# Reordering queue and engine programs of a hybrid mixer layer: weight loads behind a DRAM round trip, activations moved, a top-k search moved

## The chip, the cores and the metric

The kernel runs on one core of a Trainium2 chip. The metric is the device time of one execution in microseconds. A profiled execution also has a span, from its first to its last instruction; the device time is a little longer than the span.

## What is computed

Two blocks run one after the other on 256 tokens of width 1024, in fp32. The first block prepends 16 meta tokens (272 tokens in all) and has two layers; the change lies in the mixer of these two layers and nowhere else. The second block is untouched.

```python
for l in range(2):                                   # first block
    n = rms_norm(h, norm_mix[l])
    proj = n @ w_in[l]                               # aq ak av az aa ab bq bk bv iq ik iw
    # branch a: gated delta rule in chunks; a triangular solve per chunk
    q, k, v = silu(causal_conv(aq, ak, av)); q, k = l2_norm(q), l2_norm(k)
    lhs = eye + strict(beta * (k @ k.T) * decay)     # unit lower triangular
    sol = triangular_solve(lhs, [v * beta, k * beta * exp(gcum)])
    o_a = rms_norm(scan of the chunks) * silu(az)
    # branch b: sparse attention, the top 64 keys of each query by an index score
    score = sum_over_8_heads(relu(iq @ ik.T) * iw)
    sel = top_k(score, 64); o_b = softmax over meta keys and sel
    gates = sigmoid(n @ w_gate[l] + b_gate[l])
    h = h + (gates[0] * (o_a @ w_branch_a) + gates[1] * (o_b @ w_branch_b)) @ w_out[l]
    h = h + conv_gated_mlp(rms_norm(h, norm_ffn[l]))
# second block: dilated attention with a short convolution, then retention, each with a gated MLP
```

## The kernel before

**Weights in panels.** Every large product reads its weights in panels of 8 x 128 rows by 256 columns (1 MB). Panel (m, s) has a number m and a slot s of 0 or 1. Each goes the same way. `load` (SyncE's DMA queue, L521) brings it into `stage[s]` as two DMAs of 512 KB. `split_hi` (ScalarE, L529) copies it, rounded, into `wH[s]` as two instructions. `split_lo` (VectorE, L538) writes the remainder into `wL[s]`, again as two. `multiply` (TensorE, L551, L554, L559) first does the products with `wH`, then those with `wL`. There is one buffer for each slot, so `load` of a panel waits until `split_lo` of the panel one number lower in the same slot is done.

**Order.** The order on each engine is written out by hand, and each engine takes its instructions in that order; SyncE's queue waits in its own program before it issues. Semaphores join the engines. `at`, `full` and `read` compute the counts that are waited for. The small products of the mixer go to four PSUM banks `aux` in turn by the list `JOBS`; a bank is used again when the reader of its last product has counted up. So TensorE's first `sbq` product needs the bank of `ix10`, which ScalarE's `index_relu(1)` empties.

**The panels around the change.** In layer l, panels 0 to 6 are those of `w_in`. Panel 3 holds the index queries, panel 4 the gate z of branch a, slot 0 of panel 5 the narrow rest (80 columns), panel 6 the attention queries. Panels 7 to 10 are those of `w_gate`: `gate(i, s)` in SyncE's program is `load` of panel (7 + i, s). On ScalarE `w_in(i, ...)` for a slot first does `split_hi` of panel (i + 1, slot) and then reads the banks of panel i, so `w_in(6, ..., slots=(1,))` begins with `split_hi` of panel (7, 1), which is what `gate(0, 1)` loads. `gate_hi(i, [s])` is `split_hi` of panel (8 + i, s): `gate_hi(0, [0])` needs what `gate(1, 0)` loads, `gate_hi(0, [1])` what `gate(1, 1)` loads.

**The triangular solve.** VectorE makes the matrices `MT[b]` for the three token blocks (`decays`, `keys_and_queries`). SyncE writes them to DRAM (`kept_off`, L743) and reads their 16 x 16 diagonal blocks back as `U` (L753). VectorE inverts these (`solved`, L2180 to L2203). SyncE writes the inverses out (L758, L760) and reads them back as `X` and `A` (L763, L765). TensorE joins them into larger inverses: `below(4)`, `joined(4)`, `below(5)`, and so on.

**Programs around it.** TensorE's order is: `index_products(0)`, gate panel (7, 0), `index_products(1)`, the `sbq` and `sbk` products of `sq_att`, gate panel (7, 1), `below(4)`, the transposes `kt` and `vt`, `joined(4)`, gate panel (8, 0). VectorE's order is: `keys_and_queries(2)`, `index_scores(0)`, `solved()`, `gate_lo(0, [0])`, `split_lo` of (7, 1), `masked(4)`, `index_scores(1)`.

**Top-k.** `take_eight(n)` runs n rounds of finding the eight greatest scores and striking them out; `biased()` runs the last four rounds and makes `bias`, which `greatest(1)` and `greatest(2)` add to the attention scores. `greatest(1)` empties the bank that TensorE's `state_seen(1)` needs.

Of the kernel before, what the change touches and what calls it, by code (L numbers as in the profile page):

```python
# [235 lines left out]
def build(nc, a, places, out):  # L236
# [3 lines left out]
    with ctx:  # L240
# [4 lines left out]
        lin_read = [ctx.enter_context(nc.semaphore(f"lin_read{i}")) for i in range(4)]  # L245
# [91 lines left out]
        def diagonal(t, b):  # L337

            n = TB[b][1]
            return bass.AP(t, 0, [[META * n + META, 4 * (n // META)], [n, META], [1, META]])  # L340

        def systems(t, b):

            p0 = (64, 0, 32)[b]
            return t[p0:p0 + 4 * (TB[b][1] // META)]
# [127 lines left out]
        def at(name, l, n):  # L473
            return l * PER[name] + n
# [209 lines left out]
        def _(sp):  # L684
# [35 lines left out]
            def layer(l):  # L720
                m0 = l * M_LAYER
                if l == 0:
                    for s in range(2):
                        load(sp, 0, s, whole(w_in, 0, DC, s * PANEL))
                    parameter_rows()
                with sp.Fori(1 if l == 0 else 0, 3) as i:
                    for s in range(2):
                        load(sp, m0 + i, s, whole(w_in, l, DC, i * 512 + s * PANEL))
                for i, col in ((3, C_IQ), (4, 3 * 512)):
                    for s in range(2):  # L730
                        load(sp, m0 + i, s, whole(w_in, l, DC, col + s * PANEL))
                load(sp, m0 + 5, 0, [(k0, k0 + 4, w_in[:, l * DC + k0:l * DC + k0 + 4, C_IK:IN_COLS]) for k0 in (0, 4)], IN_COLS - C_IK)
                sp.dma_start(stage[:, 0, :, IN_COLS - C_IK:NARROW], w_in[:, l * DC:(l + 1) * DC, C_AB:C_AB + 8]).then_inc(sem["ab_in"], 16)
                load(sp, m0 + 5, 1, whole(w_in, l, DC, C_BK))
                for s in range(2):
                    load(sp, m0 + 6, s, whole(w_in, l, DC, C_BQ + s * PANEL))

                def gate(i, s):
                    load(sp, m0 + M_GATE + i, s, whole(w_gate, l, DC, i * 512 + s * PANEL))

                def kept_off(b):
                    sp.wait_ge(*read(f"kk{b}", l))
                    sp.dma_start(by_token(um[b], b), MT[b]).then_inc(sem["mt_out"], 16)  # L743

                gate(0, 0)
                gate(0, 1)
                for b in range(2):
                    kept_off(b)
                gate(1, 0)
                kept_off(2)  # L750
                sp.wait_ge(sem["mt_out"], at("mt_out", l, 48))
                for b in range(3):
                    sp.dma_start(systems(U, b), diagonal(um[b], b)).then_inc(sem["mt_in"], 16)  # L753
                if l == 0:
                    sp.wait_ge(sem["scratch"], 4 * 16)
                sp.wait_ge(sem["solved"], at("solved", l, 1))
                for b in range(3):
                    sp.dma_start(diagonal(za[b], b), systems(B, b)).then_inc(sem["inverse_out"], 16)  # L758
                for b in (1, 2):
                    sp.dma_start(diagonal(zx[b], b), systems(Bt, b)).then_inc(sem["inverse_out"], 16)  # L760
                sp.wait_ge(sem["inverse_out"], at("inverse_out", l, 80))
                for b in (1, 2):
                    sp.dma_start(X[b], by_token(zx[b], b)).then_inc(sem["inverse_in"], 16)  # L763
                for b in (1, 2, 0):
                    sp.dma_start(A[b], by_token(za[b], b)).then_inc(sem["inverse_in"], 16)  # L765
                gate(1, 1)
                with sp.Fori(2, 4) as i:
                    for s in range(2):
                        gate(i, s)
                with sp.Fori(0, 2) as i:  # L770
                    for s in range(2):
                        cols = ds(i * 512 + s * PANEL, PANEL)
                        load(sp, m0 + M_BRANCH + i, s, [(0, 4, w_a[:, ds(l * 4, 4), cols]), (4, 8, w_b[:, ds(l * 4, 4), cols])])
                with sp.Fori(0, 2) as i:
                    for s in range(2):
                        load(sp, m0 + M_OUT + i, s, whole(w_out, l, DC, i * 512 + s * PANEL))
                with sp.Fori(0, 11) as i:
                    for s in range(2):
                        load(sp, m0 + M_UP + i, s, whole(w_up, l, DC, i * PANEL + s * FF))
                with sp.Fori(0, 2) as i:  # L780
                    for p in range(6):
                        k0, n = DOWN_K[p % 3]
                        cols = ds(i * 512 + (p // 3) * PANEL, PANEL)
                        load(sp, m0 + M_DOWN + 3 * i + p // 2, p % 2,
                             [(h, min(h + 4, n), w_down[:, ds(l * FC + k0 + h, min(4, n - h)), cols]) for h in (0, 4)])
# [639 lines left out]
        def _(act):  # L1425
# [55 lines left out]
            def layer(l):  # L1481
# [10 lines left out]
                def w_in(i, to, func=Copy, slots=(0, 1), n=T):  # L1492
                    for s in slots:
                        split_hi(act, m0 + i + 1, s)
                        act.wait_ge(sem["panel_done"], 2 * (m0 + i) + s + 3)
                        for c in range(2):
                            b = 2 * s + c
                            f(to(b), lin[b][:, 0:n].unsqueeze(1), func).then_inc(lin_read[b], 1)

                def group_silu(g):  # L1500
                    act.wait_ge(sem["conv"], at("conv", l, 4 * g + 4))
                    qkv = cT[:, 4 * g:4 * g + 4, :]
                    f(qkv, qkv, Silu).then_inc(sem["silu"], 1)
# [15 lines left out]
                def swapped(to, x):  # L1519
                    for q in range(4):  # L1520
                        p0, p1 = 32 * q, 32 * (q ^ 1)
                        ins = f(to[p0:p0 + 32], x[p1:p1 + 32], Copy)
                    ins.then_inc(sem["swapped"], 1)

                def queries_swapped(s):
                    for b in range(2 * s, 2 * s + 2):
                        act.wait_ge(lin_read[b], r0 + 4)
                    swapped(iq_s[:, 2 * s:2 * s + 2, :], rawT[:, 20 + 2 * s:22 + 2 * s, META:T])

                w_in(3, lambda b: rawT[:, 20 + b:21 + b, META:T], slots=(0,), n=SEQ)  # L1530
                queries_swapped(0)
                w_in(3, lambda b: rawT[:, 20 + b:21 + b, META:T], slots=(1,), n=SEQ)
                act.wait_ge(sem["ab_in"], at("ab_in", l, 16))
                for s in range(2):
                    split_hi(act, m0 + 5, s, n=PANEL if s else NARROW)
                    act.wait_ge(sem["panel_done"], 2 * (m0 + 4) + s + 3)
                    for b in range(2 * s, 2 * s + 2):
                        f(zT[:, b, :], lin[b][:, 0:T], Silu).then_inc(lin_read[b], 1)
                    if s == 0:
                        group_silu(2)  # L1540
                        queries_swapped(1)
                act.preload_act_table_set(EXP_LN)

                def root_log(names, to, scale, h0=0):
# [50 lines left out]
                    act.wait_ge(*read(f"gb{b}", l))  # L1595
                    f(decay[b], decay[b], Exp).then_inc(sem["dec"], 1)

                split_hi(act, m0 + 6, 1)
                decays(0)
                decays(1)  # L1600
                act.wait_ge(sem["att_unit"], at("att_unit", l, 1))
                swapped(ik_s, ikr)
                w_in(6, lambda b: rawT[:, 16 + b:17 + b, :], slots=(0,))
                decays(2)
                w_in(6, lambda b: rawT[:, 16 + b:17 + b, :], slots=(1,))
                f(kdx[:, :, :], kdx[:, :, :], Exp).then_inc(sem["kdx"], 1)
                def gate_hi(i, slots=(0, 1)):
                    for s in slots:
                        split_hi(act, m0 + M_GATE + i + 1, s)
# [28 lines left out]
                            inverse_read(f"T{b}_{level}", A[b])  # L1638

                index_relu(0)  # L1640
                for b in range(4):
                    act.wait_ge(lin_read[b], r0 + 7)
                act.wait_ge(sem["rope"], at("rope", l, 1))
                f(sq_att[:, 0:4, :], rawT[:, 16:20, :], Square)
                f(sq_att[:, 4, :], bkr[:, :], Square).then_inc(sem["sq_att"], 1)
                gate_hi(0, [0])
                index_relu(1)
                root_log([f"sbq{h}" for h in range(4)] + ["sbk"], rnb, 1.0 / P)
# [333 lines left out]
        def _(dve):  # L1982
# [45 lines left out]
            def layer(l):  # L2028
# [344 lines left out]
                    own.done(v.scalar_tensor_tensor(zT[:, :, tok(b)], oA[:, :, tok(b)], pc(K_ANORM), zT[:, :, tok(b)], ALU.mult, ALU.mult))  # L2373

                greatest(0)
                biased()
                state(0)
                inverse_ready(1)
                inverse_ready(2)
                gate_lo(2, [0])  # L2380
                normed(0)
                greatest(1)
                unseen_values(1)
                gate_lo(2, [1])
# [460 lines left out]
```

## Time and profile before

| | |
|---|---|
| Device time, three runs | 1632.76, 1635.6, 1636.71 us (median 1635.6) |
| Profiled execution | 1632.76 us, span 1631.0 us |
| Mean granted clock of TensorE | 0.99 |
| TensorE (PE) busy | 1585.5 us, 97% of the span |
| VectorE (DVE) busy | 1177.9 us, 72% |
| ScalarE (ACT) busy | 904.8 us, 55% |
| GpSimd (POOL) busy | 71.1 us, 4% |
| Read from HBM | 256.70 MB |

Times of rows are microseconds from the start of the span. In the timeline a row gives start, duration, engine, line, operation, output and input, and the count of merged instructions; a bracket at the end is the idle time of the engine before it and what ended that. SPq is SyncE's sequencer, which issues DMAs. Layer 0's mixer lies between about 60 and 250, layer 1's between about 520 and 705.

### The profile page before, as it was taken

What the parts mean: (1) busy time and instruction counts of PE and PEld (TensorE: products, weight loads), DVE (VectorE), ACT (ScalarE), POOL (GpSimd) and SP (SyncE); (2) the same over time, 40 slices, a digit from 0 to 9 for tenths busy, and PEclk for the clock granted to TensorE, in tenths of its full rate; (3) what the DMA queues carried; (4) which work ended last, traced back from release to release, by engine and by line L of the source; (5) the groups of instructions that cost most, each with busy time, mean ns of one, the idle gap of its engine ahead of it and who ended that gap; (6) DMA issues with size and microseconds to landing.
All of it is one profiled execution on the core that took longest, in us unless ns stands there. A gap on an engine that the chain in (4) does not pass through costs nothing.

```text
span 1631.0 us, 34719 instructions
## 1 busy us (share of the span) xinstructions
PE 1585.5 (97%) x12673; PEld 1546.0 (95%) x12673; DVE 1177.9 (72%) x1929; ACT 904.8 (55%) x1419; POOL 71.1 (4%) x62
## 2 busy tenths in 40 slices
PE   8998999999999989999999999999999999999998
PEld 7987989999999878899999989999999999999998
DVE  7777867766559689687666668888756746678863
ACT  5663464655446745656555555665645455566642
POOL 2100001000010101000000000000000000000000
PEclk9998999999999999999999999999999999999999
DMA  6542335555555433265665554566555544546553
GB/s 207 177 143 84 104 94 182 165 170 180 171 174 156 137 97 104 67 207 173 213 196 178 167 181 128 156 197 188 181 182 186 169 134 149 182 151 196 188 184 113
DMA packets 272208, 261.41 MB, mean 160 GB/s; under 512 B 20010, under 2 KB 270534, under 8 KB 272116
## 3 DMA queue, kind: packets, MB, share of 16 engines
q1 hardware_dynamic: 270547, 256.15, 50.5%
q0 software_dynamic: 1376, 3.87, 0.7%
q8 instruction: 61, 1.00, 0.2%
q14 instruction: 32, 0.25, 0.1%
q10 hardware_dynamic: 192, 0.14, 0.0%
HBM read 256.70 MB, written 3.42 MB: 159 GB/s over the span
## 4 chain that ended last, share of the span: by engine, by line
PE 79%; DVE 12%; DMA 3%; issue 3%; ACT 2%; SPq 1%; DVEq 0%; ACTq 0%
PE lin L559 21%; PE lin L551 21%; PE lin L554 21%; PE aux L896 6%; PE lin L896 3%; DVE wL L538 3%; PE lin L605 3%; DVE cT L2070 2%; PE lin L576 1%; DVE nT L2525 1%; DMA um<-MT 1%; DMA stage<-in_w_branch_b 1%; DVE nT L2021 1%; DVE nL L2530 1%; PE lin L636 1%
## 5 line engine op out<-in xcount | busy, mean ns | idle before, releaser
L529 ACT ACTIVATE wH<-stage 128x1024 fp32r<-128x1024 f32 x488 | 493.8, 1049 | 492.6 <-PE lin L554 337.8
L538 DVE TENSOR_TENSOR wL<-stage,wH 128x1024 fp32r<-128x1024 f32 x488 | 580.6, 1232 | 136.6 <-PE lin L559 83.6
L551 PE MATMUL lin<-nH,wH 128*128 128x256 f32 (+2 forms) x2256 | 560.7, 287 | 0.7 <-DVE u L2574 0.3
L554 PE MATMUL lin<-nL,wH 128*128 128x256 f32 (+2 forms) x2256 | 554.9, 285 | 0.0
L551 PEld LDWEIGHTS lin<-nH,wH 128*128 128x128 f32 x2256 | 425.9, 189 | 4.2 <-issue 2.2
L554 PEld LDWEIGHTS lin<-nL,wH 128*128 128x128 f32 x2256 | 426.9, 189 | 1.5 <-issue 1.2
L559 PE MATMUL lin<-nH,wL 128*128 128x256 f32 (+2 forms) x2256 | 298.1, 285 | 9.5 <-DVE wL L538 9.4
L559 PEld LDWEIGHTS lin<-nH,wL 128*128 128x128 f32 x2256 | 283.7, 189 | 10.9 <-DVE wL L538 10.9
L551 PE MATMUL lin<-aH,wH 128*128 128x256 f32 (+1 forms) x704 | 172.3, 284 | 0.0
L554 PE MATMUL lin<-aL,wH 128*128 128x256 f32 (+1 forms) x704 | 172.2, 284 | 0.0
L551 PEld LDWEIGHTS lin<-aH,wH 128*128 128x128 f32 x704 | 132.9, 189 | 0.0
L554 PEld LDWEIGHTS lin<-aL,wH 128*128 128x128 f32 x704 | 132.8, 189 | 0.0
L559 PE MATMUL lin<-aH,wL 128*128 128x256 f32 (+1 forms) x704 | 92.9, 284 | 0.0
L559 PEld LDWEIGHTS lin<-aH,wL 128*128 128x128 f32 x704 | 88.3, 189 | 0.0
L2569 DVE SCALAR_TENSOR_TENSOR u<-lin,par,u 128x255 f32<-128x255 f32 x80 | 35.5, 479 | 36.1 <-ACT u L1831 35.8
L2468 DVE SCALAR_TENSOR_TENSOR u<-lin,parL,u 128x271 f32<-128x271 f32 (+1 forms) x40 | 17.8, 487 | 48.6 <-ACT u L1750 48.6
L2540 DVE TENSOR_TENSOR hT<-hT,lin 128x256 f32 (+1 forms) x32 | 12.0, 418 | 39.6 <-PE lin L559 38.1
L842 POOL TENSOR_TENSOR sq<-sq 128x544 f32<-128x544 f32 (+2 forms) x10 | 16.3, 1627 | 522.5 <-ACT sq L1440 522.4
L896 PE MATMUL lin<-wH,nH 128*128 128x256 f32 x160 | 38.0, 280 | 0.0
L896 PE MATMUL lin<-wH,nL 128*128 128x256 f32 x160 | 37.9, 279 | 0.0
L2574 DVE SCALAR_TENSOR_TENSOR u<-lin,par,u 128x254 f32<-128x254 f32 x80 | 34.5, 472 | 0.0
L1831 ACT ACTIVATE u<-lin,par 128x256 f32<-128x256 f32 x80 | 33.3, 467 | 0.0
(416 smaller groups left out, 2194.3 us busy)
## 6 DMA issues: line engine op xcount, KB each, us to landing
stage<-in_w_up SPq DMA_DIRECT2D x88, 512.0 KB, 4.6
stage<-in_ffn_w_up SPq DMA_DIRECT2D x88, 512.0 KB, 4.3
stage<-in_w_in SPq DMA_DIRECT2D x52, 512.0 KB, 4.7
stage<-in_w_down SPq DMA_DIRECT2D x40, 512.0 KB, 3.6
stage<-in_ffn_w_down SPq DMA_DIRECT2D x40, 512.0 KB, 4.2
stage<-in_w_gate SPq DMA_DIRECT2D x32, 512.0 KB, 4.4
stage<-in_even_w_in SPq DMA_DIRECT2D x24, 512.0 KB, 4.7
stage<-in_w_out SPq DMA_DIRECT2D x16, 512.0 KB, 4.1
```

The source lines that it names most:

```text
L529: nc.scalar.activation(wH[:, s, ks, 0:n], stage[:, s, ks, 0:n], ACT.Copy).then_inc(sem["whi"], 1)
L538: nc.vector.tensor_tensor(wL[:, s, ks, 0:n], stage[:, s, ks, 0:n], wH[:, s, ks, 0:n].bitcast(F32), ALU.subtract).then_inc(sem["wlo"], 1)
L551: mm = nc.tensor.matmul(banks[b][0:rows_, 0:width], wH[:, s, k, cols], xh, start=start and n == 0, stop=False)
L554: mm = nc.tensor.matmul(banks[b][0:rows_, 0:width], wH[:, s, k, cols], xl, start=False, stop=False)
L559: mm = nc.tensor.matmul(banks[b][0:rows_, 0:width], wL[:, s, k, cols], xh, start=False, stop=stop and n == len(ks) - 1)
L605: t = nc.tensor.matmul(lin[b][:, 0:width], w[:, 0, k, cols], term[x], start=first and k == 0, stop=last and k == DC - 1)
L896: return nc.tensor.matmul(o_, l_, r_, start=start, stop=stop)
L1831: f(u2[:, 2 * s + c, :], xg2[:, 2 * s + c, :] if first else lin[2 * s + c][:, 0:SEQ], Copy, scale=par[:, DEPTH + j, ds(t2 + s * FC + 2 * i ...
L2070: ins = v.scalar_tensor_tensor(acc[:, tap:T], raw[:, 0:T - tap], w, acc[:, tap:T], ALU.mult, ALU.add)
L2468: own.done(v.scalar_tensor_tensor(acc, x, w, acc, ALU.mult, ALU.add))
L2569: own.done(v.scalar_tensor_tensor(u2[:, q, 1:SEQ], (xg2[:, q, :] if first else lin[q])[:, 0:SEQ - 1], w, u2[:, q, 1:SEQ], ALU.mult, ALU.add))
L2574: v.scalar_tensor_tensor(u2[:, q, 2:SEQ], (xg2[:, q, :] if first else lin[q])[:, 0:SEQ - 2], w, u2[:, q, 2:SEQ], ALU.mult, ALU.add).then_i ...
```

## The change

There are four edits, each of which runs in both layers.

1. SyncE's queue: `gate(0, 1)` is issued after the reads of `U` instead of before the stores of `MT`. `gate(1, 0)` is issued after the reads of `A` instead of before the third store.
2. ScalarE, early: `group_silu(2)` stands before `queries_swapped(0)`, and `queries_swapped(1)` directly behind the reads of panel 3; both stood behind the first half of panel 4.
3. ScalarE, later: `split_hi` of panel (6, 1) stands behind `swapped(ik_s, ikr)` instead of before `decays(0)`. The squares `sq_att` stand before `index_relu(0)` instead of behind it.
4. VectorE: `biased()` stands behind `normed(0)` instead of directly behind `greatest(0)`.

```diff
--- before.py
+++ after.py
@@ -743,14 +743,12 @@
                     sp.dma_start(by_token(um[b], b), MT[b]).then_inc(sem["mt_out"], 16)
 
                 gate(0, 0)
-                gate(0, 1)
-                for b in range(2):
+                for b in range(3):
                     kept_off(b)
-                gate(1, 0)
-                kept_off(2)
                 sp.wait_ge(sem["mt_out"], at("mt_out", l, 48))
                 for b in range(3):
                     sp.dma_start(systems(U, b), diagonal(um[b], b)).then_inc(sem["mt_in"], 16)
+                gate(0, 1)
                 if l == 0:
                     sp.wait_ge(sem["scratch"], 4 * 16)
                 sp.wait_ge(sem["solved"], at("solved", l, 1))
@@ -763,8 +761,7 @@
                     sp.dma_start(X[b], by_token(zx[b], b)).then_inc(sem["inverse_in"], 16)
                 for b in (1, 2, 0):
                     sp.dma_start(A[b], by_token(za[b], b)).then_inc(sem["inverse_in"], 16)
-                gate(1, 1)
-                with sp.Fori(2, 4) as i:
+                with sp.Fori(1, 4) as i:
                     for s in range(2):
                         gate(i, s)
                 with sp.Fori(0, 2) as i:
@@ -1528,17 +1525,16 @@
                     swapped(iq_s[:, 2 * s:2 * s + 2, :], rawT[:, 20 + 2 * s:22 + 2 * s, META:T])
 
                 w_in(3, lambda b: rawT[:, 20 + b:21 + b, META:T], slots=(0,), n=SEQ)
+                group_silu(2)
                 queries_swapped(0)
                 w_in(3, lambda b: rawT[:, 20 + b:21 + b, META:T], slots=(1,), n=SEQ)
+                queries_swapped(1)
                 act.wait_ge(sem["ab_in"], at("ab_in", l, 16))
                 for s in range(2):
                     split_hi(act, m0 + 5, s, n=PANEL if s else NARROW)
                     act.wait_ge(sem["panel_done"], 2 * (m0 + 4) + s + 3)
                     for b in range(2 * s, 2 * s + 2):
                         f(zT[:, b, :], lin[b][:, 0:T], Silu).then_inc(lin_read[b], 1)
-                    if s == 0:
-                        group_silu(2)
-                        queries_swapped(1)
                 act.preload_act_table_set(EXP_LN)
 
                 def root_log(names, to, scale, h0=0):
@@ -1595,15 +1591,21 @@
                     act.wait_ge(*read(f"gb{b}", l))
                     f(decay[b], decay[b], Exp).then_inc(sem["dec"], 1)
 
-                split_hi(act, m0 + 6, 1)
                 decays(0)
                 decays(1)
                 act.wait_ge(sem["att_unit"], at("att_unit", l, 1))
                 swapped(ik_s, ikr)
+                split_hi(act, m0 + 6, 1)
                 w_in(6, lambda b: rawT[:, 16 + b:17 + b, :], slots=(0,))
                 decays(2)
                 w_in(6, lambda b: rawT[:, 16 + b:17 + b, :], slots=(1,))
                 f(kdx[:, :, :], kdx[:, :, :], Exp).then_inc(sem["kdx"], 1)
+                for b in range(4):
+                    act.wait_ge(lin_read[b], r0 + 7)
+                act.wait_ge(sem["rope"], at("rope", l, 1))
+                f(sq_att[:, 0:4, :], rawT[:, 16:20, :], Square)
+                f(sq_att[:, 4, :], bkr[:, :], Square).then_inc(sem["sq_att"], 1)
+
                 def gate_hi(i, slots=(0, 1)):
                     for s in slots:
                         split_hi(act, m0 + M_GATE + i + 1, s)
@@ -1638,11 +1640,6 @@
                             inverse_read(f"T{b}_{level}", A[b])
 
                 index_relu(0)
-                for b in range(4):
-                    act.wait_ge(lin_read[b], r0 + 7)
-                act.wait_ge(sem["rope"], at("rope", l, 1))
-                f(sq_att[:, 0:4, :], rawT[:, 16:20, :], Square)
-                f(sq_att[:, 4, :], bkr[:, :], Square).then_inc(sem["sq_att"], 1)
                 gate_hi(0, [0])
                 index_relu(1)
                 root_log([f"sbq{h}" for h in range(4)] + ["sbk"], rnb, 1.0 / P)
@@ -2373,12 +2370,12 @@
                     own.done(v.scalar_tensor_tensor(zT[:, :, tok(b)], oA[:, :, tok(b)], pc(K_ANORM), zT[:, :, tok(b)], ALU.mult, ALU.mult))
 
                 greatest(0)
-                biased()
                 state(0)
                 inverse_ready(1)
                 inverse_ready(2)
                 gate_lo(2, [0])
                 normed(0)
+                biased()
                 greatest(1)
                 unseen_values(1)
                 gate_lo(2, [1])
```

## Rows read from the trace of the kernel before

**Rows 1.** The page: busy time by engine, and DMA issues (KB each, us to landing).
```profile
PE 1585.5 (97%) x12673; PEld 1546.0 (95%) x12673; DVE 1177.9 (72%) x1929; ACT 904.8 (55%) x1419; POOL 71.1 (4%) x62
...
stage<-in_w_gate SPq DMA_DIRECT2D x32, 512.0 KB, 4.4
```

**Rows 2.** Timeline of TensorE in layer 0, six places.
```profile
82.31 2.10 PE L559 MATMUL lin<-nH,wL 128*80 128x272 f32 x8 [3.01 <-DVE wL L538]
...
107.84 1.02 PE L896 MATMUL aux<-gtri,c 128*128 128x512 f32 x2
...
127.36 2.56 PE L896 MATMUL aux<-sq_att,c 128*128 128x272 f32 x10
...
144.25 3.78 PE L896 MATMUL aux<-X,ML 128*128 128x128 f32 x16 [2.82 <-DMA A<-za]
...
151.79 1.39 PE L896 MATMUL aux<-Y,A 128*128 128x128 f32 x11
...
194.13 1.42 PE L896 MATMUL aux<-S,cT 128*128 128x128 f32 x8 [1.66 <-DVE Pm L2314]
```

**Rows 3.** Timeline of SyncE's queue in layer 0: issues of DMAs.
```profile
95.49 12.19 SPq L521 DMA_DIRECT2D stage<-in_w_gate  x4
...
117.40 0.37 SPq L743 DMA_DIRECT2D um<-MT  x1
122.25 1.20 SPq L753 DMA_DIRECT2D U<-um  x3
134.38 1.13 SPq L758 DMA_DIRECT2D za<-B  x3
...
140.85 0.98 SPq L521 DMA_DIRECT2D stage<-in_w_gate  x2
```

**Rows 4.** Timeline of ScalarE in layer 0.
```profile
75.49 2.55 ACT L1522 ACTIVATE iq_s<-rawT 32x512 f32<-32x512 f32 x4
...
105.04 1.75 ACT L1522 ACTIVATE ik_s<-ikr 32x272 f32<-32x272 f32 x4 [1.90 <-DVE ikr L2262]
...
113.78 2.01 ACT L529 ACTIVATE wH<-stage 128x1024 fp32r<-128x1024 f32 x2 [1.95 <-PE lin L554]
...
118.66 1.15 ACT L1628 ACTIVATE rl<-aux 128x512 f32<-128x512 f32 x2 [2.08 <-PE aux L896]
119.71 1.11 ACT L1644 ACTIVATE sq_att<-rawT 128x1088 f32<-128x1088 f32 x1
...
126.49 2.06 ACT L1628 ACTIVATE rl<-aux 128x512 f32<-128x512 f32 x4 [1.05 <-PE aux L896]
...
148.00 1.06 ACT L529 ACTIVATE wH<-stage 128x1024 fp32r<-128x1024 f32 x1 [0.24 <-DMA stage<-in_w_gate]
```

**Rows 5.** Timeline of VectorE in layer 0.
```profile
66.20 4.63 DVE L538 TENSOR_TENSOR wL<-stage,wH 128x1024 fp32r<-128x1024 f32 x4
...
104.93 2.35 DVE L538 TENSOR_TENSOR wL<-stage,wH 128x1024 fp32r<-128x1024 f32 x2
...
120.27 0.27 DVE L2212 TENSOR_SCALAR score<-rl,iw 128x128 f32<-128x128 f32 x1
...
126.64 0.17 DVE L2180 TENSOR_SCALAR B<-U 68x8 f32<-68x8 f32 x1 [2.98 <-DMA U<-um]
...
180.97 0.62 DVE L2233 MAX8 m<-work 128x8 f32<-128x128 f32 x2
...
188.80 0.69 DVE L2356 COPY S<-aux 128x512 f32<-128x512 f32 x1 [2.44 <-PE aux L896]
```

**Rows 6.** Timeline of TensorE in layer 1.
```profile
543.38 1.23 PE L559 MATMUL lin<-nH,wL 128*80 128x272 f32 x8 [0.62 <-DVE wL L538]
...
601.63 3.79 PE L896 MATMUL aux<-X,ML 128*128 128x128 f32 x16 [4.14 <-DMA A<-za]
```

**Rows 7.** Timeline of SyncE's queue in layer 1, the third store.
```profile
577.43 0.37 SPq L743 DMA_DIRECT2D um<-MT  x1
```

**Rows 8.** Windows of layer 0: length, busy time by engine, granted clock, DMA share, GB/s.
```profile
135.00:144.00 9.00, 3.99 (x16) 3.67 (x16) 8.51 (x16) 0.00 (x0) 0.00 (x0) 0.60 0.62 162
```

## The prediction, made before the change was run

> **What bounds the kernel now.** I read the page first: TensorE is busy for 97% of the span [rows 1], so the time changes only where its idle gaps grow or shrink. The list of who waited for whom puts almost all of its gaps inside the two mixers; the timeline of TensorE there gives their places [rows 2]. Three matter. At 82.31 it has waited 3.01 us for the low half of the narrow panel (5, 0). At 144.25 it has waited 2.82 us for A, the end of the triangular solve's round trip through DRAM. At 194.13 it has waited 1.66 us for a bank that `greatest(1)` empties. Layer 1 has 0.62 us and 4.14 us at the first two places [rows 6]. Then I read the queue of SyncE [rows 3, 7] and ScalarE and VectorE in order [rows 4, 5], since the edits move work there, and asked of each moved step what stands behind it in its engine's program.
>
> **Edit 1, SyncE: two loads go behind the round trip.** Before, the load of panel (7, 1) is issued by 107.7 and that of (8, 0) ahead of the third store of MT at 117.40 [rows 3]. What they feed is ScalarE's program. `split_hi` of (7, 1) runs at 113.78, and everything of this stage stands behind it: the reads of panel 6's second half, `sq_att`, `index_relu(0)` at 118.66. `split_hi` of (8, 0) stands before `index_relu(1)` at 126.49 [rows 4]. VectorE's `index_scores(0)` needs the first relu and stands before `solved()` [rows 5]. TensorE's `sbq` products at 127.36 need a bank that the second relu empties, and gate panel (7, 1) and `below(4)` stand behind them [rows 2]. So both loads become parts of the chain that they were to stand behind: a first hold before the solve, a second after it. I follow layer 0, on the clock of the trace.
>
> - Third store: 117.40, later by 2.4 for edit 3 (below): 119.8.
> - It lands: now alone in the queue, without a load beside it. Before, with one, 4.85 us [from 117.40 to 122.25, rows 3]. The bound below is 3.0, between that and nothing; I take 3.8: 123.6.
> - Reads of U issued, 1.2 [rows 3], and two issues of the load, 0.8 (those at 140.85 took 0.98 for two): 125.6.
> - The load's second half lands, 4.4 [rows 1]: 130.0. Bounds 3.4 and 6.
> - ScalarE: the second half's split 1.06 [rows 4], reads and a small exponential 0.8 (the time between the end of the split at 115.79 and 116.58, where the idle time before 118.66 begins), `sq_att` now ahead, 1.11 and by its size another 0.4, first relu 0.6 (half of 1.15): 133.9.
> - VectorE: `index_scores(0)` from 120.27 to 123.66, where the idle 2.98 begins, 3.4; the solve from 126.64 until the export at 134.38, 7.7 [rows 3, 5]: 145.0 instead of 134.38.
> - Second hold: from the export to the following load's last split is 148.00 + 1.06 - 134.38 = 14.7 in the old order, where the load (of (8, 1)) stands behind the same five reads of X and A [rows 3, 4]. Now (8, 0) is the first load there. ScalarE comes free at 159.7. Bounds 12.5 and 16.
> - Second relu to the end of the `sbq` and `sbk` products: 126.49 to about 129.6 [rows 2, 4], 3.1; gate panel (7, 1), 48 matmuls at about 0.126 (eight such take 1.23 with the end of the last at the full clock [rows 6]), 6.0: 168.8. With the low clock's share taken apart:
> - Clock. In 135 to 144, around the old waits, the granted clock is 0.60 of full [rows 8], so it has fallen to 1.2 from 2.4 GHz for a good part. TensorE now stands for over 20 us and starts low; I add 2.1 (bounds 0 and 5): 170.9.
>
> `below(4)` starts at 170.9 instead of 144.25, 26.7 late. The old stretch from there to `joined(4)` at 151.79, 7.5 us, was partly at the low clock and waited for ScalarE behind the split at 148.00; now the clock is up and ScalarE free, and I give back 2.0 (bounds 0 and 3). Layer 0: +24.7, with edit 3 in it. In layer 1 the chain from the third store to `below(4)` took 601.63 - 577.43 = 24.2 [rows 6, 7] against 26.85 in layer 0 [rows 2, 3], and the new chain takes the same in both but for 0.3 of narrower panels: +24.7 + 2.65 - 0.3 = +27.0. Edit 1 saves the 2.82 and 4.14 us for A, since `below(4)` now comes long after it; that is in these sums.
>
> The Trainium skill (DMA: Bandwidth & Descriptors, Rules for kernel authors) advises to issue a DMA early and wait for it late; edit 1 does the opposite for two loads whose landing the trace had wholly hidden. The same page's fit (Anatomy of one DMA), about 2.0 us and bytes over 436 GB/s, gives 3.2 us for a load of 512 KB where the row has 4.4 [rows 1]; by it, an estimate, the sum would be about 5 us smaller over both layers.
>
> **Edit 2, ScalarE early.** VectorE waits for the second copies of the queries, done at 78.04 [rows 4], before it turns to the narrow panel, and TensorE waits for that until 82.31. The silu must now wait for the end of the convolution at 66.20 [rows 5]. Then silu 1.1 (the row of `sq_att` has the same shape), copies 2.55, split of (4, 1) 2.0 [rows 4]: 71.9, about 0.8 after TensorE comes to that panel, 8.2 us before the wait for (5, 0) begins at 79.3 (6.0 for a panel, 2.2 for the narrow one's high part). The second copies then end 2 to 3 us earlier. So most of the wait goes, some returns one panel before: -2.5 of 3.0 in layer 0, -0.5 of 0.6 in layer 1. Bounds over both: -3.6 and 0.
>
> **Edit 3, the split of (6, 1).** Moved behind the copies at 105.04, which come 0.6 earlier since `decays(0)` no longer waits for it: they end at 106.2, the first half of the split at 107.3. VectorE's `split_lo` of it, at 104.93 before [rows 5], starts only then and ends 2.4 later than 107.28. Behind it is `keys_and_queries(0)`, which empties the bank TensorE needs at 107.84 [rows 2]. So TensorE loses 2.4, and the third store comes 2.4 later; both are the same delay, counted once above. Bounds 0 and 3. The earlier `sq_att` costs its 1.5 in the chain above; its products were never late.
>
> **Edit 4, top-k.** The last four rounds and the bias run from 180.97 to 186.36 (188.80 less 2.44) [rows 5], covered by TensorE's gate panel; afterwards VectorE is idle 2.44 us and then follows TensorE to `greatest(1)`. Moved behind `normed(0)`, the cover is gone: 5.4 us stand straight before `greatest(1)`, for which TensorE already waits 1.66 [rows 2]. What filled the old place is waiting: nothing there can start earlier, as its inputs come from TensorE. +5.4 per layer, and +1.0 for a longer time at the low clock after a gap of 7 us (bounds 0 and 2).
>
> **Sum.** 24.7 + 27.0 - 2.5 - 0.5 + 2 x 6.4 = 61.5 on the profiled execution's own 1632.76: 1694.3. The median of the three runs is 2.8 higher; I say 1695.
>
> **Rivals.**
> - *Only the first hold costs.* The second load would land in the shadow of the reads of A, and `below(4)` would start 9.9 after the export (144.25 less 134.38): 154.9 and not 170.9. That is 16 less in each layer, less the 2 given back: 1695 - 28 = 1667. Against it: `index_relu(1)` is behind the split in program order, and TensorE needs 9 us of work between it and `below(4)`.
> - *The clock costs more.* If TensorE runs at 1.2 GHz for all the work from the relu to `joined(4)` (15 us) and until 8 us after the top-k gap, instead of the 4 us in each that I count, half of the rest is lost: some 7 per layer, 1709. The window shows a low clock around waits of 3 us, but its mean still holds a part at full [rows 8].
> - The Trainium skill (TensorE: Matmul & The Clock Gate, Part 1: The HAM clock gate) says that the clock has these two levels, falls when TensorE idles and returns under sustained work. The trace's 0.60 agrees; the page speaks for a short low stretch more than for a long one.
> - *It is faster.* The store and the reads of U without loads beside them bring U sooner, the waits for A (2.82 and 4.14) and for (5, 0) (3.63) go, and nothing else moves: 1635.6 - 10.6 = 1625. The point that decides: ScalarE must pass the split of (7, 1) before the first relu is wanted at 118.66. The load can't be issued before the third store at 117.40 has landed, so I see no way.
> - *No change*: the top-k and the holds would have to lie in slack; TensorE has none in these places. About 1635.
>
> **How the numbers follow.** Forecast 0.80; only one hold 0.07; clock 0.08; faster 0.03; no change 0.02. The landings may miss by 2 us at each of four holds, the clock terms by 2 to 3 us per layer, the returns by 3: not all one way, so 1679 to 1711 holds the forecast's own cases and the edge of the clock rival. A change under 0.3% could not be told from none here.
>
> **What would show it.** In the profile after: ScalarE idle for some 13 us before the split of (7, 1), ended by the load; again over 20 us before that of (8, 0); the export near 145; TensorE idle for over 20 us ahead of the products of `sq_att`, and no wait for A. No wait of 3 us at the narrow panel. TensorE waiting about 7 us for Pm before `state_seen(1)`. Wrong would be a load that lands before the third store, or a relu that runs ahead of a split.

## The result, and the profile after

The changed kernel takes 1692.34 us (median of four runs, 1690.02 to 1695.82). The kernel before takes 1636.15 us beside it (four runs, 1632.76 to 1642.19). The ratio is 1.0341, with a 95% interval of 1.0304 to 1.0379: 56 us slower, where 1695 was forecast, 59 above the three runs' median. The profiled execution took 1692.85 us with a span of 1691.0.

TensorE's busy time hardly moved, 1589.6 us against 1585.5 [rows 1], and neither did any other engine's. The profiled span is 60.0 us longer than before; 4.1 of these are TensorE's busy time, the rest is TensorE standing still. The list of who waited for whom gives its waits in layer 0's mixer (total, count, longest):

```profile
PE aux L893 <- ACT rl L1630: 29.0, 2, 25.8
PE aux L893 <- DVE Pm L2311: 7.0, 1, 7.0
PE aux L893 <- DVE MT L2163: 1.9, 1, 1.9
PE lin L551 <- ACT rawT L1495: 1.2, 1, 1.2
```

Each of the four edits has its line: the banks that the relus empty (edit 1), the bank of `greatest(1)` (edit 4), the bank behind the moved split (edit 3), and the late reads of panel 3 (edit 2). No wait for A is left. The timeline of TensorE in layer 0, the counterpart of [rows 2], shows where they lie:

```profile
81.25 1.14 PE L559 MATMUL lin<-nH,wL 128*80 128x272 f32 x8
...
107.73 1.10 PE L893 MATMUL aux<-gtri,c 128*128 128x512 f32 x2 [1.91 <-DVE MT L2163]
...
129.69 1.61 PE L893 MATMUL aux<-ikr,rawT 64*128 64x256 f32 x8 [3.27 <-ACT rl L1630]
157.07 4.87 PE L893 MATMUL aux<-sq_att,c 128*128 128x272 f32 x10 [25.77 <-ACT rl L1630]
...
167.91 1.95 PE L893 MATMUL aux<-X,ML 128*128 128x128 f32 x16
169.69 2.78 PE L1078 MATMUL aux<-c,cT 128*16 128x128 f32 x24
172.31 1.95 PE L893 MATMUL aux<-Y,A 128*128 128x128 f32 x16
...
220.85 2.05 PE L893 MATMUL aux<-S,cT 128*128 128x128 f32 x8 [6.97 <-DVE Pm L2311]
```

`below(4)` stood at 144.25 and now stands at 167.91; `state_seen(1)` went from 194.13 to 220.85. SyncE's queue and ScalarE show how that came (compare [rows 3, 4]). The queue first:

```profile
107.61 10.10 SPq L743 DMA_DIRECT2D um<-MT  x3
119.52 1.19 SPq L750 DMA_DIRECT2D U<-um  x3
120.76 1.04 SPq L521 DMA_DIRECT2D stage<-in_w_gate  x2
140.54 1.18 SPq L756 DMA_DIRECT2D za<-B  x3
```

Then ScalarE, which stands for 13.18 us at the split of (7, 1) and for 23.88 us at that of (8, 0), both ended by the load:

```profile
124.59 1.06 ACT L529 ACTIVATE wH<-stage 128x1024 fp32r<-128x1024 f32 x1 [13.18 <-DMA stage<-in_w_gate]
125.90 1.06 ACT L529 ACTIVATE wH<-stage 128x1024 fp32r<-128x1024 f32 x1 [0.25 <-DMA stage<-in_w_gate]
...
129.06 1.06 ACT L1630 ACTIVATE rl<-aux 128x512 f32<-128x512 f32 x2
154.00 1.06 ACT L529 ACTIVATE wH<-stage 128x1024 fp32r<-128x1024 f32 x1 [23.88 <-DMA stage<-in_w_gate]
155.39 1.06 ACT L529 ACTIVATE wH<-stage 128x1024 fp32r<-128x1024 f32 x1 [0.33 <-DMA stage<-in_w_gate]
156.35 2.04 ACT L1630 ACTIVATE rl<-aux 128x512 f32<-128x512 f32 x4
```

The relus at 156.35 had their inputs long before and waited for nothing but this split; TensorE's 25.77 us end at 157.07, when the first of them has emptied its bank.

The windows around the wait (length, busy times, granted clock, DMA share, GB/s), the counterpart of [rows 8]:

```profile
128.00:157.00 29.00, 1.61 (x8) 1.13 (x8) 14.32 (x46) 4.79 (x8) 0.00 (x0) 0.56 0.39 113
157.00:162.00 5.00, 4.93 (x12) 3.79 (x13) 4.13 (x9) 3.32 (x8) 0.00 (x0) 0.50 0.02 6
162.00:168.00 6.00, 6.00 (x49) 6.00 (x49) 2.94 (x8) 3.71 (x4) 0.00 (x0) 1.00 0.00 0
```

The granted clock is 0.50 (1.2 GHz) for the first 5 us of work after the wait and 1.00 (2.4 GHz) for the gate panel. The products of `sq_att` took 4.87 us there and 2.56 before [rows 2]. In layer 1 the pattern repeats: 23.41 us before the products of `sq_att`, 7.05 us before `state_seen(1)`.

### The profile page after: what moved, and what is told of

Same layout as the page of the kernel before. It is cut to its first block, busy times and chain, and to the rows that moved or that the text cites. A ratio compares the mean times of both kernels' runs of the same rounds, so it can differ in the third digit from the quotient of the medians.

```text
span 1691.0 us, 34747 instructions
## 1 busy us (share of the span) xinstructions
PE 1589.6 (94%) x12673; PEld 1549.4 (92%) x12673; DVE 1178.2 (70%) x1929; ACT 906.7 (54%) x1419; POOL 70.5 (4%) x62
## 4 chain that ended last, share of the span: by engine, by line
PE 77%; DVE 12%; ACT 3%; issue 3%; DMA 3%; SPq 1%; DVEq 0%; ACTq 0%
PE lin L551 20%; PE lin L554 20%; PE lin L559 20%; PE aux L893 6%; PE lin L893 3%; DVE wL L538 3%; PE lin L605 3%; DVE cT L2067 2%; DMA stage<-in_w_gate 1%; PE lin L576 1%; ACT wH L529 1%; DVE nT L2522 1%; PE lin L636 1%; DMA stage<-in_w_branch_b 1%; DVE nT L2018 1%
## 5 line engine op out<-in xcount | busy, mean ns | idle before, releaser
L893 PE MATMUL aux<-sq_att,c 128*128 128x272 f32 x20 | 9.7, 674 | 49.2 <-ACT rl L1630 49.2
L893 PEld LDWEIGHTS aux<-sq_att,c 128*128 128x128 f32 x20 | 6.4, 332 | 52.1 <-issue 50.2
L2465 DVE SCALAR_TENSOR_TENSOR u<-lin,parL,u 128x271 f32<-128x271 f32 (+1 forms) x40 | 17.8, 488 | 50.8 <-ACT u L1747 50.8
```

The lines of the kernel that those rows point to most:

```text
L893: return nc.tensor.matmul(o_, l_, r_, start=start, stop=stop)
L2465: own.done(v.scalar_tensor_tensor(acc, x, w, acc, ALU.mult, ALU.add))
```

## The experiments

All of them start from the kernel before or from the changed one and alter the order of steps only. Ratios are to the kernel before, run on the same chip beside them, with 95% intervals; microseconds are the ratio's part of its median.

### The four edits one by one

**The queue alone.**

```diff
                 gate(0, 0)
-                gate(0, 1)
-                for b in range(2):
+                for b in range(3):
                     kept_off(b)
-                gate(1, 0)
-                kept_off(2)
...
                     sp.dma_start(systems(U, b), diagonal(um[b], b))...
+                gate(0, 1)
...
-                gate(1, 1)
-                with sp.Fori(2, 4) as i:
+                with sp.Fori(1, 4) as i:
```

> Edit 1 alone (SyncE's queue), everything else as before. My theory (both loads become parts of the chain that they feed): +38 to +45 us on before, two thirds of the whole change and more; TensorE idle over 20 us before the products of sq_att in each layer. If only the first hold cost anything, it would be about +12 us. If the queue edit only brought U sooner, it would be 0 to -5 us.

Measured 1676.79 us, ratio 1.0246 (1.023 to 1.0261): +40 us. The waits of TensorE in layer 0:

```profile
PE aux L893 <- ACT rl L1625: 26.8, 2, 24.9
PE lin L559 <- DVE wL L538: 3.1, 1, 3.1
```

Nearly the same wait as in the whole change (24.9 us here, 25.8 there), and the old 3.1 us at the narrow panel, which edit 2 is not there to remove. The queue makes about seven tenths of the loss.

**The early silu and copies alone.**

```diff
                 w_in(3, ..., slots=(0,), n=SEQ)
+                group_silu(2)
                 queries_swapped(0)
                 w_in(3, ..., slots=(1,), n=SEQ)
+                queries_swapped(1)
...
-                    if s == 0:
-                        group_silu(2)
-                        queries_swapped(1)
```

> Edit 2 alone (silu and query copies earlier). My theory: the 3.01 us wait for the narrow panel in layer 0 and the 0.62 us in layer 1 go, a wait of about 1 us for the split and reads before panel (4, 1) comes: -2 to -3 us in the profile, at the edge of what the runs can tell. Rival, the delayed split gives all of it back: 0.

Measured 1634.23 us, ratio 0.998 (0.9969 to 0.999): -3 us. It is the one edit that gains. In its profile the stretch from the start of panel (4, 0) to the first product of the head squares, read from the timelines, went from 19.11 to 16.53 us in layer 0 and from 15.88 to 15.42 in layer 1. Layer 0 keeps 1.3 us of new waiting one panel earlier:

```profile
PE lin L551 <- ACT rawT L1498: 1.3, 1, 1.3
```

**The split of (6, 1) alone**, behind `swapped(ik_s, ikr)`; `sq_att` stays where it was.

```diff
-                split_hi(act, m0 + 6, 1)
                 decays(0)
                 decays(1)
                 act.wait_ge(sem["att_unit"], at("att_unit", l, 1))
                 swapped(ik_s, ikr)
+                split_hi(act, m0 + 6, 1)
```

> First part of edit 3 alone (split of (6, 1) behind the ik copies; sq_att stays). My theory: VectorE's low half of that panel ends 2.3 us later, TensorE waits 1.9 to 2.4 us for the bank before gb2, in each layer, and the third store of MT comes as much later: +4 us. Rival, the earlier decays(0) gives it back: 0.

Measured 1639.66 us, ratio 1.0017 (1.0003 to 1.0031): +3 us. The new line in both layers' lists of waits is

```profile
PE aux L896 <- DVE MT L2166: 1.9, 1, 1.9
```

**The top-k rounds alone.**

```diff
                 greatest(0)
-                biased()
...
                 normed(0)
+                biased()
```

> Edit 4 alone (the last four rounds of top-k and the bias behind normed(0)). My theory: 5.4 us of VectorE lose their cover and stand before the bank that state_seen(1) needs; the wait of 1.66 us grows to about 7; with the low clock +11 to +14 us for both layers. Rival, hidden: 0.

Measured 1645.03 us, ratio 1.0061 (1.0043 to 1.008): +10 us. TensorE's wait for that bank is 7.1 us in each layer, 5.4 to 5.5 more than the 1.66 of before:

```profile
PE aux L896 <- DVE Pm L2314: 7.1, 1, 7.1
```

That is less than the 11 to 14 that I had expected; the interval ends at +13. What the low clock adds, which I had put at 1.0 per layer, can be read in the profiles: from `state_seen(1)` to the products of `sqo` TensorE takes 28.95 and 28.83 us in the two layers, against 28.23 and 28.16 before, so 0.7 each. The rest of the miss lies ahead of the top-k rounds, in a stretch that the edit does not touch: from panel (4, 0) to `joined(4)` layer 0 takes 84.3 us in this profile and 86.7 before.

### The two holds apart

**The first hold alone**: the load of (7, 1) behind the reads of U, (8, 0) ahead of the third store as before.

```diff
                 gate(0, 0)
-                gate(0, 1)
...
                     sp.dma_start(systems(U, b), diagonal(um[b], b))...
+                gate(0, 1)
```

> Before, with the load of panel (7, 1) alone moved behind the reads of U; (8, 0) stays ahead of the third store. The first hold alone. My theory: ScalarE stands about 10 us at the split of (7, 1), the first relu and the solve come 5 to 7 us later, below(4) with them: +10 to +14 us over both layers. Rival, the landing is hidden: 0.

Measured 1656.6 us, ratio 1.0125 (1.0102 to 1.0147): +20 us, more than expected. The queue in layer 0:

```profile
117.94 0.37 SPq L743 DMA_DIRECT2D um<-MT  x1
122.22 1.20 SPq L752 DMA_DIRECT2D U<-um  x3
123.47 1.05 SPq L521 DMA_DIRECT2D stage<-in_w_gate  x2
143.83 1.18 SPq L758 DMA_DIRECT2D za<-B  x3
```

ScalarE's split, the same layer:

```profile
129.34 1.06 ACT L529 ACTIVATE wH<-stage 128x1024 fp32r<-128x1024 f32 x1 [16.94 <-DMA stage<-in_w_gate]
```

I had taken the round trip of the changed kernel, where the third store is alone and lands in 2.2 us (117.35 to 119.52). Here the load of (8, 0) runs beside it and it takes 4.3. The load of (7, 1) is slower too: its second half is split 8.4 us after the reads of U begin (122.22 to 130.58), in the changed kernel 6.4 (119.52 to 125.90); why is not shown. The inverses are exported at 143.83 instead of 134.38 [rows 3], 9.5 us late, and not 5 to 7. TensorE's wait for A, which the changed kernel has lost, is there again with 5.2 us.

This is not all of the loss. In the profiled execution, which took 25 us more than that of before, where the medians differ by 20, the chain is only a part. From panel (4, 0) to `state_seen(1)` the two layers take 8.4 and 9.3 us more than before; another 4.7 and 2.5 us are lost in the stage behind it, which the edit does not touch (last section).

**The second hold alone**: (7, 1) early as before, (8, 0) behind the reads of A.

```diff
                 gate(0, 0)
                 gate(0, 1)
-                for b in range(2):
+                for b in range(3):
                     kept_off(b)
-                gate(1, 0)
-                kept_off(2)
...
-                gate(1, 1)
-                with sp.Fori(2, 4) as i:
+                with sp.Fori(1, 4) as i:
```

> Before, with the load of panel (8, 0) alone moved behind the reads of A; (7, 1) stays early. The second hold alone. My theory: index_relu(1) waits for that load behind its split, TensorE idles over 15 us in each layer before the products of sq_att: +22 to +28 us over both layers. If only the first hold cost anything: 0 or some us less than before, since U comes sooner.

Measured 1658.47 us, ratio 1.0143 (1.012 to 1.0165): +23 us. The rival by which only the first hold costs anything has fallen. ScalarE in layer 0 stands 21.48 us at the split of (8, 0), then does the second relu:

```profile
143.89 1.06 ACT L529 ACTIVATE wH<-stage 128x1024 fp32r<-128x1024 f32 x1 [21.48 <-DMA stage<-in_w_gate]
146.39 1.06 ACT L529 ACTIVATE wH<-stage 128x1024 fp32r<-128x1024 f32 x1 [1.45 <-DMA stage<-in_w_gate]
147.36 2.04 ACT L1625 ACTIVATE rl<-aux 128x512 f32<-128x512 f32 x4
```

TensorE's wait behind it is 19.4 us in layer 0 and 19.5 in layer 1. The two holds make 20 and 23 us by themselves, 43 against the 40 of the queue edit as a whole; the difference is within the intervals.

### Is it ScalarE's order?

**The changed kernel with the split of (8, 0) behind the second relu and the roots.** The queue stays that of the changed kernel.

```diff
                 index_relu(0)
-                gate_hi(0, [0])
                 index_relu(1)
                 root_log([f"sbq{h}" for h in range(4)] + ["sbk"], rnb, 1.0 / P)
                 root("sbk", rnb, 0.0)
+                gate_hi(0, [0])
                 gate_hi(0, [1])
```

> The changed kernel, whole, with one step of ScalarE's program moved: the split of (8, 0) stands behind index_relu(1) and the roots of sq_att instead of before them. The queue is that of the changed kernel. My theory (it is ScalarE's order, not the late load as such, that makes the second hold): TensorE's wait of 25.8 us falls to a few, and some waits move to the copies of Y behind the split of (8, 1): 15 to 25 us faster than the changed kernel, 1667 to 1677. Rival (TensorE needs the panel itself, or the DMA traffic is what costs): as the changed kernel, 1692.

Measured 1673.22 us, ratio 1.023 (1.0209 to 1.0252), +38 us: by the ratios 18 us less than the changed kernel. The load of (8, 0) comes as late as ever, its split runs at 154.65, and nearly half of the queue's loss is gone. So most of the second hold is not the late load as such but the relu behind it in one program. The products of `sq_att` now start without a wait:

```profile
133.92 5.12 PE L893 MATMUL aux<-sq_att,c 128*128 128x272 f32 x10
```

What remains in layer 0:

```profile
PE aux L893 <- DVE Pm L2311: 7.1, 1, 7.1
PE aux L1078 <- ACT Y L1634: 4.0, 1, 4.0
PE aux L893 <- ACT rl L1630: 3.2, 1, 3.2
PE aux L893 <- DMA A<-za: 2.5, 1, 2.5
```

The copies of Y now stand behind the splits of (8, 0) and (8, 1), as expected. The wait of 25.8 us is gone; the 3.2 us of the list are the wait behind the first relu, which the changed kernel has too (3.27 at 129.69).

### Sq_att, and the parts together

**The changed kernel with `sq_att` back behind `index_relu(0)`.**

```diff
-                for b in range(4):
-                    act.wait_ge(lin_read[b], r0 + 7)
-                act.wait_ge(sem["rope"], at("rope", l, 1))
-                f(sq_att[:, 0:4, :], rawT[:, 16:20, :], Square)
-                f(sq_att[:, 4, :], bkr[:, :], Square).then_inc(sem["sq_att"], 1)
...
                 index_relu(0)
+                for b in range(4):
+                    act.wait_ge(lin_read[b], r0 + 7)
+                act.wait_ge(sem["rope"], at("rope", l, 1))
+                f(sq_att[:, 0:4, :], rawT[:, 16:20, :], Square)
+                f(sq_att[:, 4, :], bkr[:, :], Square).then_inc(sem["sq_att"], 1)
```

> The changed kernel with the second part of edit 3 alone undone: the squares sq_att stand behind index_relu(0) again. My theory: they lie in the chain from the load of (7, 1) to the solve, 1.5 us in each layer: 3 us faster than the changed kernel, seen as an export of the inverses 1.5 us earlier after the third store. Rival, they were covered: no difference.

Measured 1688.75 us, ratio 1.0312 (1.0291 to 1.0333). The intervals of this and of the changed kernel overlap, so the runs alone don't settle it. The queue does: from the reads of U (119.38) to the export (139.10) are 19.7 us here, and 21.0 (119.52 to 140.54) in the changed kernel. In layer 1 it is 19.6 against 21.0.

```profile
119.38 1.19 SPq L750 DMA_DIRECT2D U<-um  x3
120.61 1.04 SPq L521 DMA_DIRECT2D stage<-in_w_gate  x2
139.10 1.18 SPq L756 DMA_DIRECT2D za<-B  x3
```

**The changed kernel with the old queue** (edit 1 undone, the others kept; the edit is the first diff of this section, reversed).

> The changed kernel with edit 1 undone (queue as before; edits 2, 3 and 4 stay). My theory: the queue is 40 to 46 us of the 56, so this runs at +11 to +15 us on before, 1646 to 1650, and the parts add up. Rival: the edits need each other, and the rest alone costs nothing or over 20 us.

Measured 1647.57 us, ratio 1.0057 (1.0039 to 1.0076): +9 us, a little under what was expected. With the queue's +40 and some 3 us of `sq_att` (1.3 and 1.4 in the queue of the two layers), which count only where the queue is late, that is 52 of the measured 56, within the intervals.

### A version that uses it

The silu and the second copies come forward, but only behind the reads of panel 3's second half. The third store goes out without a load beside it, and the load of (8, 0) follows the reads of U. ScalarE does what others wait for before what it would itself wait for.

```diff
                 gate(0, 0)
                 gate(0, 1)
-                for b in range(2):
+                for b in range(3):
                     kept_off(b)
-                gate(1, 0)
-                kept_off(2)
...
                     sp.dma_start(systems(U, b), diagonal(um[b], b))...
+                gate(1, 0)
...
                 queries_swapped(0)
                 w_in(3, ..., slots=(1,), n=SEQ)
+                group_silu(2)
+                queries_swapped(1)
...
-                gate_hi(0, [0])
                 index_relu(1)
                 root_log([f"sbq{h}" for h in range(4)] + ["sbk"], rnb, 1.0 / P)
                 root("sbk", rnb, 0.0)
-                gate_hi(0, [1])
+                gate_hi(0, [0])
                 below(4)
...
+                gate_hi(0, [1])
                 gate_hi(1, [0])
                 below(5)
```

> A version that uses what the traces show. On before: the silu and the second query copies come forward, but behind the split and reads of panel 3's second half; all three stores of MT are issued together and (8, 0) is loaded behind the reads of U, so the store has no load beside it; ScalarE does the second relu and the roots before the split of (8, 0), and the copies of Y and vt before the split of (8, 1). My theory: the waits for (5, 0) (3.0, 0.6), part of those for wL (3.5, 1.8) and A (2.8, 4.1) go: 8 to 13 us faster than before, 1623 to 1628. Rival, the waits return elsewhere: within 0.3% of before.

Measured 1626.17 us, ratio 0.9946 (0.9927 to 0.9964): 9 us faster than the kernel before. No run takes its three parts separately. Timeline of TensorE in layer 0:

```profile
79.67 1.15 PE L559 MATMUL lin<-nH,wL 128*80 128x272 f32 x8
...
130.56 2.27 PE L559 MATMUL lin<-nH,wL 128*128 128x272 f32 x16 [0.37 <-DVE wL L538]
136.97 3.08 PE L895 MATMUL aux<-X,ML 128*128 128x128 f32 x16 [4.13 <-DMA A<-za]
```

The waits for the narrow panel are gone in both layers: the stretch from panel (4, 0) to the head squares is 15.03 us in each, where the changed kernel has 16.46 and 15.44. The wait for wL ahead of `below(4)` is 0.37 us. The wait for A did not shrink as I had expected. It is 4.1 and 4.7 us (before: 2.82 and 4.14), since TensorE now reaches it sooner too; what it still waits for is the chain from the solve through DRAM.

## Why the prediction was right, point by point

**Edit 1, the two holds: the mechanism held, and its sizes missed by a little, most of them one way.** For layer 0 on the clock of the trace, with edit 2's 2.5 us taken off:

| Step | Forecast | Measured |
|---|---|---|
| Third store issued | 117.3 | 117.35 |
| U read, load issued (end) | 123.1 | 121.8 |
| Load's second half split from | 127.5 | 125.90 |
| Inverses exported | 142.5 | 140.54 |
| ScalarE free again | 157.2 | 156.35 |
| `below(4)` | 168.4 | 167.91 |
| `joined(4)` | 174.0 | 172.31 |

In this trace panel (4, 0) starts 0.67 us later than before (65.77, before 65.10), which no edit brings. Each measured time is therefore 0.7 us earlier against the forecast than the table shows, and that the third store agrees to a tenth is luck: edit 3 cost 0.5 less than taken, and the later start hides it.

The largest single miss is the landing of the third store: 3.8 us taken, 2.2 measured, under the lower bound of 3.0 that I had set. I had no row of such a store alone, and neither the 3.8 nor the bound was worked out from one. The load of (7, 1) landed 4.6 us after the last issue that the chain of work shows for it, close to the 4.4 taken. The second hold took the other way: 15.8 us (140.54 to 156.35) against 14.7; 0.7 of it is the queue, which reaches the load 7.15 us after the export (147.69) and not 6.47 (140.85, rows 3). The clock term was of the right size: 2.1 was added for it, and the products of `sq_att` took 2.3 longer. Returned between `below(4)` and `joined(4)` were 3.1 us (7.54 before, 4.40 after), where 2.0 was given and 3 was the bound.

**Edit 2: right.** The stretch with the narrow panel shrank by 2.65 us in layer 0 (19.11 to 16.46) and 0.44 in layer 1 (15.88 to 15.44); 2.5 and 0.5 were forecast, and 1.20 us came back one panel earlier, where 0.8 was named.

**Edit 3: right, a little too dear.** 1.91 us of waiting in each layer against 2.4. That is inside the bounds of 0 and 3. The 1.5 us of `sq_att` in the chain are shown as 1.3 by the queue.

**Edit 4: right.** 6.97 and 7.05 us instead of 1.66: +5.3 to +5.4.

**The sum.** From panel (4, 0) to `state_seen(1)` layer 0 took 155.1 us against 129.0 (220.85 - 65.77, 194.13 - 65.10), +26.1 where the steps give 24.7 - 2.5 + 5.4 = 27.6. Layer 1 took 151.1 against 122.6 (707.14 - 556.02, 651.12 - 528.56), +28.6 where they give 27.0 - 0.5 + 5.4 = 31.9. In layer 1 two terms make the miss: from the third store to `below(4)` were 49.05 us (606.58 to 655.63) where the forecast has 50.8, and 3.4 us came back up to `joined(4)` (7.82 before, 4.40 after) where 2.0 was given.

So the steps are 4.9 us too dear in sum. The profiled spans differ by 60.0 all the same, where the sum gave 61.5, as 5.4 us were lost outside these stretches and only 2.0 had been given for that, for the low clock behind the top-k gap. The stage behind `state_seen(1)` lost 3.0 of them (28.23 to 28.93 and 28.16 to 30.45), the rest of the program 2.4 that no step accounts for. That the total came so near is in part luck. The step from the sum to the forecast was rough too: 61.5 on the median of 1635.6 would be 1697, and 1695 is close to the 1694.3 of the profiled execution. The forecast was 59 above the median and the measurement is 56.

**The rivals.** Only one hold: fallen by the second hold alone, +23 us. The clock costing more: fallen by the windows, with a granted clock of 1.00 from 162 on, where the rival has the low clock up to `joined(4)` at 172.31. Behind the top-k gap it was 0.50 up to 225 and 1.00 from 227 on, some 6 us after the wait, between the 4 that I counted and the rival's 8. The Trainium skill (TensorE: Matmul & The Clock Gate, Part 1: The HAM clock gate) has the clock return under sustained work; the rows agree, with 0.50 in the first 5 us of work and 1.00 after them. Faster and no change: only edit 2, a twentieth of the sum, has that sign.

The loads landed in some 4 us, and what came out smaller was the store, with 2.2 us. The fit of the Trainium skill (DMA: Bandwidth & Descriptors, Anatomy of one DMA) is stated for DMAs that GpSimd issues, and these come from SyncE. It gives, as estimates, 3.2 us for 512 KB, which would have taken about 5 us off the sum, 1690, and 2.6 us for the store's 256 KB, near the 2.2 measured.

## What to carry to other kernels

A load that is moved in a queue must be priced at its reader: look at which instruction first needs it, and at everything that stands behind that instruction in its engine's program. Here two loads of 1 MB, hidden before, cost 40 us because relus that others waited for stood behind their splits; with the second of them moved ahead nearly half of it came back. In an engine with an order of its own, put what others wait for ahead of what the engine itself may wait for, and fill an engine's idle time before a wait, not after it (the top-k rounds: 5.4 us each).

## What the runs showed that I had not expected

**The store to DRAM is slower beside a load, by 0.8 to 2.7 us.** The third store of MT (256 KB) was followed by the reads of U after 4.85 us with the load of (8, 0) just ahead of it [rows 3], after 4.3 in the first-hold experiment, also with that load, and after 2.17 us alone. Over all the runs and both layers it is 3.0 to 4.85 us with the load ahead of it and 2.2 in every run without. The chain of work of the changed kernel has it as

```profile
117.35 2.16 DMA um<-MT
```

**The same work at a lower clock.** The stage from `state_seen(1)` to the products of `sqo` has the same TensorE instructions in all kernels, and took 28.2 us before and 33.0 in the first-hold experiment. Windows of layer 0 (as above; after the length comes PE's busy time), before and then there:

```profile
194.13:222.36 28.23, 26.17 (x164) 21.46 (x165) 16.09 (x38) 15.55 (x35) 0.00 (x0) 0.94 0.12 38
```

```profile
203.29:236.25 32.96, 28.46 (x165) 23.29 (x166) 16.16 (x38) 15.67 (x35) 0.00 (x0) 0.85 0.11 33
```

The granted clock is 0.94 and 0.85. TensorE waits 1.7 us for `vn` in the one and 4.2 in the other. In the version that gains, the stage takes 30.7 and 29.9 us in the two layers. What brings the clock down there was not tried, nor how much of the longer wait for `vn` comes of it. Together they move the time of a layer by up to 5 us without any change in the stage itself, so an experiment that is worth 10 us has to be read by its stages as well as by its total.
